# A ninth pair with seven block products in the first half of a down projection

## The edit

In the first half of the columns, pair 8 goes from the last run of row pairs to a seven of its own directly behind pair 7. That half grows from 60 to 62 units, the sevens from 17 to 18, and the 2 row units of pair 8 fall away. `SECOND_HALF` names the first seven of the second half, which the old index would no longer find. The last seven now sits in the other buffer of `pair_stage`, so the final gain (`gfin`) takes buffer 0.

```diff
 SEVEN, LATE = 7, 2
-DOWN_PAIRS = [[[9, 10, 11], 0, [12], 1, [13], 2, [14], 3, [15], 4, [16], 5, [17], 6, [18], 7, [8, 19, 20, 21]],
+DOWN_PAIRS = [[[9, 10, 11], 0, [12], 1, [13], 2, [14], 3, [15], 4, [16], 5, [17], 6, [18], 7, 8, [19, 20, 21]],
               [[9, 10], 0, [11], 1, [12], 2, [13], 3, [14], 4, [15], 5, [16], 6, [17], 7, 8, [18, 19, 20, 21]]]
...
+SECOND_HALF = min(j for j in SEVEN_FIRST if DOWN[j][2] == 1)
...
-        gfin = pair_stage[:, 1, :, :].rearrange("p a n -> p (a n)")
+        gfin = pair_stage[:, 0, :, :].rearrange("p a n -> p (a n)")
...
-                        if j == SEVEN_FIRST[SEVEN + LATE - 1]:
+                        if j == SECOND_HALF:
                             pe.wait_ge(seven_free, 1)
-                        product_seven(j, j in (SEVEN_FIRST[0], SEVEN_FIRST[SEVEN + LATE - 1]), j + 3 == SEVEN_END[c])
+                        product_seven(j, j in (SEVEN_FIRST[0], SECOND_HALF), j + 3 == SEVEN_END[c])
```

## The computation

```python
D_FF = ((8 * D_MODEL // 3 + 255) // 256) * 256      # 5632
...
h = rmsnorm(x, g_ffn[l])
u = causal_dwconv(h @ w_up[l], ffn_conv_w[l]) + ffn_conv_b[l]
gate, val = jnp.split(u, 2, axis=-1)
x = x + (jax.nn.silu(gate) * val) @ w_down[l]       # (256 x 5632) @ (5632 x 2048)
...
return rmsnorm(x, g_final)
```

## Baseline

| | |
|---|---|
| time, median of 3 (us) | 1939.0 (1938.92 to 1939.13) |
| the profiled execution's own time (us) | 1938.28 |
| span of the profile (us) | 1936.4 |
| PE busy | 1922.4 us, 99% |
| DVE busy | 1442.2 us, 74% |
| ACT busy | 1074.2 us, 55% |
| share of PE in the chain that ended last | 97% |

### One profiled run, no edit

One profiled execution on the slowest core, in us unless ns is written; L12 is line 12 of the kernel. 1 busy time (PEld: TensorE's weight loads), 2 busy tenths in 40 slices (PEclk: granted clock), 3 DMA queues, 4 the chain that ended last, 5 costly groups with the idle time before them and its releaser, 6 DMA issues.

```text
span 1936.4 us, 26739 instructions
## 1 busy us (share of the span) xinstructions
PE 1922.4 (99%) x9785; PEld 1630.0 (84%) x9785; DVE 1442.2 (74%) x2065; ACT 1074.2 (55%) x1575; POOL 45.8 (2%) x73
## 2 busy tenths in 40 slices
PE   8999999999999999999999999999999999999998
PEld 7888888888888888888888888888888888888886
DVE  7877675656677675656768766888887887889898
ACT  5545676654444676664544544555555555555554
POOL 1000030000000020000100000000000000000000
PEclk9999999999999999999999999999999999999999
DMA  8755455455665545545666545566666666666664
GB/s 311 234 201 170 143 155 157 145 163 183 199 206 177 150 153 176 161 150 182 212 191 187 159 164 185 183 193 186 187 192 186 190 188 184 193 218 197 198 199 168
DMA packets 246965, 357.09 MB, mean 184 GB/s; under 512 B 15318, under 2 KB 136496, under 8 KB 246364
## 3 DMA queue, kind: packets, MB, share of 16 engines
q1 hardware_dynamic: 245148, 349.08, 57.4%
q0 software_dynamic: 1584, 6.54, 1.0%
q10 hardware_dynamic: 144, 0.26, 0.0%
HBM read 352.69 MB, written 3.16 MB: 184 GB/s over the span
## 4 chain that ended last, share of the span: by engine, by line
PE 97%; DVE 1%; DMA 1%; ACT 0%; issue 0%; SPq 0%; DVEq 0%; ACTq 0%
PE acc L454 22%; PE acc L447 11%; PE acc L431 11%; PE acc L433 11%; PE acc L432 11%; PE acc L1182 4%; PE acc L1181 4%; PE acc L1183 4%; PE acc L1442 3%; PE acc L1441 3%; PE acc L1440 3%; PE aux L511 2%; PE aux L1112 1%; PE aux L1442 1%; PE aux L1441 1%; PE aux L1440 1%
## 5 line engine op out<-in xcount | busy, mean ns | idle before, releaser
L394 DVE TENSOR_TENSOR sb_w_lo<-sb_stage,sb_w_hi 128x1024 fp32r<-128x1024 f32 x477 | 583.6, 1226 | 273.1 <-ACT sb_w_hi L389 266.3
L389 ACT ACTIVATE sb_w_hi<-sb_stage 128x1024 fp32r<-128x1024 f32 x477 | 503.1, 1057 | 360.6 <-PE acc L447 123.1
L454 PE MATMUL acc<-sb_xT,sb_w_hi 128*128 128x512 f32 x1856 | 445.7, 391 | 0.0
L454 PEld LDWEIGHTS acc<-sb_xT,sb_w_hi 128*128 128x128 f32 x1856 | 340.8, 188 | 65.8
L447 PEld LDWEIGHTS acc<-sb_xT,sb_w_lo 128*128 128x128 f32 x1856 | 238.7, 191 | 9.3
L447 PE MATMUL acc<-sb_xT,sb_w_lo 128*128 128x256 f32 x1856 | 243.0, 283 | 0.0
L431 PE MATMUL acc<-sb_w_hi,sb_mT 128*128 128x512 f32 x560 | 224.7, 401 | 0.3 <-DVE sb_mT L534 0.3
L433 PE MATMUL acc<-sb_w_hi,sb_mT 128*128 128x512 f32 x560 | 218.6, 390 | 0.0
L432 PE MATMUL acc<-sb_w_lo,sb_mT 128*128 128x512 f32 x560 | 218.4, 390 | 0.0
L431 PE MATMUL acc<-sb_w_hi,sb_xT 128*128 128x512 f32 x384 | 155.9, 406 | 0.0
L433 PE MATMUL acc<-sb_w_hi,sb_xT 128*128 128x512 f32 x384 | 150.1, 391 | 0.0
(11 more groups left out here) (424 smaller groups left out, 2865.7 us busy)
## 6 DMA issues: line engine op xcount, KB each, us to landing
sb_stage<-w_in SPq DMA_DIRECT2D x232, 512.0 KB, 4.2
sb_stage<-w_up SPq DMA_DIRECT2D x176, 512.0 KB, 3.7
sb_stage<-w_out SPq DMA_DIRECT2D x96, 512.0 KB, 3.8
sb_stage<-w_down SPq DMA_DIRECT2D x54, 512.0 KB, 6.7
sb_pair_stage<-w_down SPq DMA_DIRECT2D x34, 512.0 KB, 5.1
sb_stage<-w_kv SPq DMA_DIRECT2D x16, 512.0 KB, 6.9
sb_kvb<-w_in SPq DMA_DIRECT2D x16, 512.0 KB, 6.3
sb_stage<-w_ukv SPq DMA_DIRECT2D x16, 512.0 KB, 3.8
```

Source lines behind the costliest of these rows:

```text
L389: act.activation(w_hi[:, j % RING, 0:size], stage[:, j % RING, 0:size], ACT.Copy).then_inc(hi_ready, 1)
L394: dve.tensor_tensor(w_lo[:, j % RING, 0:size], stage[:, j % RING, 0:size], w_hi[:, j % RING, 0:size].bitcast(F32), ALU.subtract).then_inc( ...
L454: mm = pe.matmul(acc[:, 2 * pair + c, :], hi[:, k, c * P:(c + 1) * P], both, start=first and k == 0, stop=last and k == 3)
```

## Measured

About level: a run takes 0.19% more time than it did.

The changed kernel takes 1942.8 us (median of 14 runs, 1941.54 to 1945.13), beside 1939.14 us for the kernel before (14 runs, 1938.41 to 1939.73). The ratio is 1.0019, 95% interval 1.0011 to 1.0028: 3.7 us slower, where 1939.1 with a range of 1937.9 to 1941.0 was forecast. The runs also lie wider apart, 3.6 us in place of 1.3.

What follows compares the result with a forecast made beforehand. PE was taken to set the down projection's time, with DVE busy just ahead of it. From 1939.0 us, 0.68 saved on matmuls and 0.8 of waiting inside pair 8 gave 1939.1 us, range 1937.9 to 1941.0.

Steps and rivals of the forecast that it cites:

- three matmuls fewer save 0.68 us: Pair 8, first half: 21 matmuls in place of 24, 0.225 us each, saved directly since PE never waits there.
- PE would wait about 0.8 us inside pair 8: First half: DVE's lead of 1.67 us at pair 7, less 2.44 us, leaves a wait of about 0.8 us.
- The step that failed: Rows behind pair 8 cost DVE 1.22 and PE 2.70 us each, so the lead should return before the second half.
- the sum: Whole kernel: 1939.0 - 0.68 + 0.8 = 1939.1 us, no change that counts.
- The way to slower that was named: Second half: DVE does not regain 4.7 us, PE waits in pair after pair, up to 1943.0 us; slower 0.05.
- A rival that looked good in the trace: Follow-up theory, no chance given: SyncE's queue holds loads of rows 57 to 59, rows land late; load moved, 1940.8 us.

Runs made afterwards that it cites:

- the three edits of it that leave VectorE's additions in place: Changed kernel with the second half's first seven loaded behind row 59: 1942.67 us; with pair 8's block sums on 8 columns: 1942.03; with both: 1940.97.
- its edit: Kernel before, with the load of the second half's first seven waiting for pair 7's remainders, which holds the loads of rows 53 to 55: 1948.07 us.
- both kernels with the additions moved: Changed kernel with four additions behind the accumulator additions: 1939.88 us; the same with the load moved and pair 8's block sums cut as well: 1938.22 us.

## Afterwards

### Why the prediction was wrong

The main cause of the 3.7 us: the ninth seven pushes back VectorE's addition into x that frees an accumulator, and TensorE waits for it, 2.0 us from start to start in the trace. VectorE works in a fixed order, and this addition (`add_to_x` of the first 512 columns) stands behind eight additions of the sevens. When only the last four of those were moved behind `add_to_x`, with every load and all work kept, the wait was gone and the kernel took 1939.88 us beside 1939.55 for the kernel before, in place of 1942.8 beside 1939.14: 3.3 of 3.7 us came back. About 0.9 of these 3.3 us are another matter, which moved with the same edit: the last stores of the output ended later in the changed kernel.

- **That three matmuls fewer save 0.68 us was right in size.** PE starts one every 0.227 us. With the additions moved, one load moved and most of pair 8's block sums left out the first half has no wait left, and the stretch from the first to the last down matmul is 227.58 us with 0.7 us of waiting in it, beside 227.57 without any before.
- **That PE would wait about 0.8 us inside pair 8 was right.** VectorE needs 7.2 us for a seven and PE 4.7, and its lead behind pair 7 was 1.67 us. Measured: 0.9 us from start to start at 1795.3 us. With most of the block sums of pair 8 left out that wait vanished.
- **The step that failed: with VectorE's lead back before the second half, nothing more was to be paid there.** The prediction compared 1.22 us of VectorE with 2.70 us of PE for each row unit. For the weights that came out: the lead was nothing inside pair 8 and 3.4 us at the first unit of the second half (its remainder done at 1811.1, wanted at 1814.5). At the same place the kernel before had 5.4 us. VectorE can't prepare the rows at its own pace and idled 3.2 us ahead of their remainders, in both kernels: the raw weights have four slots, so the load of row unit 61, the last of the first half, is asked for only when row unit 57's remainder is done. But it was the wrong lead to look at. What PE lacked at the start of the second half was not a weight but an accumulator, which the sum put at nothing, and its release stands in VectorE's order behind the remainder of unit 61, eight additions of 0.72 us and two more remainders. That release had 4.2 us to spare before (done 1809.9, wanted 1814.1). Pair 8 put a whole seven ahead of it, so that the additions of the sevens began 7.6 us later (1799.4 to 1807.0), and one remainder fewer stands behind their start, 1.1 us: it came 6.4 us later, while PE, with two row units fewer but a seven more, came only 0.4 us later. 1816.3 against 1814.5 is the 1.9 us late that the trace shows. The Trainium skill (Perfetto Trace Analysis, Optimization Strategy) says to find the gaps on the engine that one optimizes, the semaphore behind each and the instruction that updates it, and then how to make that dependency start sooner or finish faster. The changed kernel's trace agrees: its largest gap in the down projection, 1.7 us, leads to `add_to_x`, and starting that sooner took the gap away. Before the change there was no gap to find; the 4.2 us show only when "done" is set beside "wanted".
- **The way to slower that was named had the right cause in part, but the wrong place and a chance of 5%; that its 1943.0 us lie near 1942.8 is luck.** It saw that the sums into x fall into fewer row units, and looked for waits in pair after pair of the second half, 4.7 us in all. The trace has no wait there: PE is busy for all 100 us from 1820 to 1920. It has 3.7 us in three waits elsewhere, less 0.7, and 1.2 us behind the last matmul.
- **The end of the program was left out.** Behind the last matmul the changed kernel takes 10.2 us in place of 9.0, and 0.9 us of that are the last stores. In the profiles of the changed kernel and of the three edits of it that leave VectorE's additions in place the three smaller stores of SyncE took 2.7 to 2.8 us to land, with a fetch of instructions of 1.0 us among them; in the kernel before, in its edit and in both kernels with the additions moved they took 2.3, with no such fetch or a shorter one ahead of the last store. That the fetch delays the stores fits all eight profiles, but no run tested it.
- **A rival that looked good in the trace did not hold.** In the changed kernel the loads of row units 57 to 59 stand in SyncE's queue behind one that may start only at 1789.5 us. With that load moved behind them the kernel took 1942.67 us, no gain; with most of pair 8's block sums left out as well it was worth about 1.1 us (1942.03 to 1940.97).
- **What stays open is the end.** Each kernel with the ninth seven waits 0.3 to 0.9 us for a remainder near 1921 to 1924 us, save one that only just misses it (0.31 us between two starts). The kernel before showed no such wait in its one profile, an execution 0.9 us faster than its median, with 0.5 us to spare (a remainder done at 1920.3, wanted at 1920.8); in its last batch of four rows the second followed the first in 1.8 us, in the other profiles in 2.4 to 3.3. The kernel before with loads of its rows held back has this wait, too, so the ninth seven isn't needed for it. Whether the other executions of the kernel before have it wasn't seen. With the moved additions the kernel is level with the one before: the 0.7 us saved are paid for by 0.9 us inside pair 8 and by this.

### What to carry to other kernels

When work is moved onto an engine that prepares operands, follow everything that this engine releases, not only the operands: accumulators and buffers are freed in its program order, and slack there is read from the trace as "done" against "wanted". Where an engine has both urgent releases and additions that nobody wants yet, order them by when they are wanted; here four additions moved took away a wait of 2.0 us, and the time fell by 3.3. A saving of 0.7 us on a full PE is smaller than one wait for a helper engine that is already busy for 19.55 of 20 us.

### What the runs showed of the hardware

After PE had been idle for 5.3 us (1796.3 to 1801.6, in the kernel before with its rows held) its granted clock was 0.50 of full, 1.2 GHz, from 1801.5 to 1806, where matmuls of 512 columns started every 0.43 us in place of 0.227, and was back at 0.99 in the next stretch: 2.1 us on top of the wait. After the waits of 0.5 to 1.7 us in the changed kernel only the next start was 0.11 us late. The Trainium skill (TensorE: Matmul & The Clock Gate, Wait — 56ns, not 53.3ns?) gives 426.7 ns from start to start for 512 columns at the lower clock, with which the 0.43 us agree; for the full clock it gives 215.7 ns, and here 227 were measured, which decides for this kernel.

The same 512 KB load took unequal time to land. In the profiles of the changed and edited kernels the second row of the last batch of four had its hi part started 2.4 to 3.3 us behind the first, in the kernel before 1.8 us, with the loads issued at the same pace (four in 3.77 us). That spread is as large as the slack that the order left. It may be why the changed kernel's times lie wider apart, which no run tested.

In four profiles an 8 KB fetch of instructions, 1.0 us long, fell among the last stores of the output, and the program ended 4.4 us behind the issue of the last store. In the four others, with no such fetch or one of 0.4 us ahead of that store, it ended 3.5 us behind it.
